# Seven of the attention's probability copies on ScalarE in place of VectorE

**Trace summary.** The page is one execution under the profiler, slowest core; times in us unless marked ns, Lnnn a source line. Parts: engine busy times, 40 slices in busy tenths (PEclk is TensorE's granted clock), DMA queues, the critical chain, the costliest instruction groups (busy, mean ns, idle before and its releaser), DMA issues.

```text
span 1647.3 us, 32088 instructions; the slowest of 8 cores (1616.2 to 1647.3 us)
## 1 busy us (share of the span) xinstructions
PE 1485.2 (90%) x12020; PEld 874.6 (53%) x12020; DVE 601.8 (37%) x1492; ACT 446.0 (27%) x971; POOL 151.8 (9%) x189
## 2 busy tenths in 40 slices
PE   2356999998799989799999999999999999999984
PEld 1134888555655776554444444444444444444663
DVE  0043035446865346511012422423423323323457
ACT  2343123346665457611321011010010010010134
POOL 1000023101110000010000000000000000000033
PEclk9986889997599999899999999999999999999997
DMA  9999877889996659596354444453354444545259
GB/s 205 228 165 159 165 128 115 128 132 143 165 157 103 128 136 182 197 164 108 64 102 77 75 84 73 77 103 65 65 103 77 74 83 76 98 82 114 42 71 148
DMA packets 107701, 191.82 MB, mean 116 GB/s; under 512 B 10352, under 2 KB 27616, under 8 KB 107552
## 3 DMA queue, kind: packets, MB, share of 16 engines
q0 software_dynamic: 79936, 152.58, 58.2%
q1 hardware_dynamic: 27616, 37.20, 7.6%
HBM read 317.12 MB, written 18.31 MB: 204 GB/s over the span
## 4 chain that ended last, share of the span: by engine, by line
PE 79%; DMA 12%; DVE 4%; issue 3%; ACT 2%; POOL 0%; DVEq 0%; ACTq 0%; SPq 0%; POOLq 0%
PE ps L1521 29%; PE ps L1509 27%; DMA ring<-wada_u 8%; PE ps L1284 8%; PE ps L1421 5%; PE ps L1292 4%; DMA xc<-xT 2%; DMA fring<-wff_u 2%; PE ps L1196 1%; PE ps L1356 1%; PE ps L1534 0%; DVE S L715 0%; PE ps L1403 0%; DVE PTs L737 0%; PE ps L1381 0%
## 5 line engine op out<-in xcount | busy, mean ns | idle before, releaser
L1521 PE MATMUL ps<-HID,fring 128*128 128x512 bf16 (+3 forms) x3200 | 485.3, 313 | 0.0
L1521 PEld LDWEIGHTS ps<-HID,fring 128*128 128x128 bf16 x3200 | 253.7, 98 | 223.0
L1509 PE MATMUL ps<-MTA,fring 128*128 128x512 bf16 (+2 forms) x1600 | 272.1, 313 | 7.6 <-DMA fring<-wff_u 5.9
L1509 PE MATMUL ps<-GU,fring 128*128 128x512 bf16 (+2 forms) x1600 | 270.2, 312 | 0.0
L1131 ACT ACTIVATE rl<-ps 128x512 f32<-128x512 f32 (+2 forms) x200 | 86.1, 458 | 662.3 <-PE ps L1509 661.3
L873 DVE TENSOR_TENSOR ACC<-ps,ACC 128x512 f32<-128x512 f32 (+2 forms) x352 | 173.4, 516 | 237.9 <-PE ps L1521 237.0
L819 DVE TENSOR_TENSOR HID<-rl 128x512 bf16<-128x512 f32 (+2 forms) x192 | 93.0, 512 | 357.0 <-ACT rl L1131 357.0
L1509 PEld LDWEIGHTS ps<-MTA,fring 128*128 128x128 bf16 x1600 | 126.1, 98 | 123.5 <-issue 11.3
L1509 PEld LDWEIGHTS ps<-GU,fring 128*128 128x128 bf16 x1600 | 126.3, 98 | 116.3 <-issue 3.0
L1284 PE MATMUL ps<-ring,HT 128*128 128x256 bf16 (+1 forms) x1008 | 129.4, 298 | 2.2 <-ACT GU L960 2.2
L1284 PEld LDWEIGHTS ps<-ring,HT 128*128 128x128 bf16 (+1 forms) x1008 | 107.5, 108 | 22.8 <-issue 4.5
(11 more groups left out here) (207 smaller groups left out, 1209.1 us busy)
## 6 DMA issues: line engine op xcount, KB each, us to landing
fring<-wff_u POOLq DMA_DIRECT2D x64, 1024.0 KB, 8.8
ring<-wada_u POOLq DMA_DIRECT2D x40, 1024.0 KB, 16.4
ring<-win_u POOLq DMA_DIRECT2D x12, 1024.0 KB, 9.8
ring<-wout_u POOLq DMA_DIRECT2D x10, 1024.0 KB, 16.7
XT<-xT SPq DMA_DIRECT2D x16, 608.0 KB, 36.4
fring<-wada_u POOLq DMA_DIRECT2D x8, 1024.0 KB, 8.8
xc<-xT SPq DMA_DIRECT2D x16, 256.0 KB, 17.4
xc<-xT SPq DMA_DIRECT2D x32, 128.0 KB, 8.4
```

What stands on the lines that cost most here:

```text
L1509: i = e.matmul(ps[FBANK[(1, G)]][:, 0:n], w[:, kc, j % 2, :], tiles_of(MTA if kc < 8 else MTG, kc % 8, (o, n)), start=kc == 0, stop=kc == 15)
L1521: i = e.matmul(ps[FBANK[(2, G)]][:, 0:n], w[:, k8, (m % 4) * 128:(m % 4 + 1) * 128], HID[:, (g * 8 + k8) % 16, o:o + n], start=k8 == 0, st ...
```

**Timings so far.**

| | us |
|---|---|
| median of 3 runs (lowest to highest) | 1635.72 (1631.51 to 1636.25) |
| the profiled execution | 1649.66 |
| its span on the slowest core, core 3 | 1647.3 |
| spans of all cores | 1616.2 to 1647.3 |
| busy in the span: TensorE, VectorE, ScalarE, GpSimd | 1485.2, 601.8, 446.0, 151.8 |
| the copies of L737: first and last start, from the span's start | 391.8 and 519.0 |

**Task.**

```python
def sink_attend(q, k, v, bias, valid, sinks):
    logits = jnp.einsum('...qkgd,...jkd->...kgqj', q, k).astype(jnp.float32) * scale + bias
    logits = jnp.where(valid, logits, -1e30)
    m = jnp.maximum(jnp.max(logits, axis=-1, keepdims=True), sink)
    p = jnp.exp(logits - m)
    probs = p / (jnp.sum(p, axis=-1, keepdims=True) + jnp.exp(sink - m))
    return jnp.einsum('...kgqj,...jkd->...qkgd', probs.astype(v.dtype), v)
...
h = rmsnorm(x, g_pre_mix) * (1 + sc_m) + sh_m
q, k, v, gu, gv = jnp.split(h @ w_in, SPLITS, axis=-1)
attn_out = attend(q, k, v)
gmlp_out, v_rows = gmlp_spatial_gate(jax.nn.gelu(gu), jax.nn.gelu(gv), gmlp_w_s, gmlp_b_s, gmlp_v_gain)
merged = jnp.concatenate([rmsnorm(attn_out, g_attn_out), rmsnorm(gmlp_out, g_gmlp_out)], axis=-1)
x = x + gt_m * rmsnorm(merged @ w_out, g_post_mix)
h = rmsnorm(x, g_pre_ff) * (1 + sc_f) + sh_f
f = jnp.square(jax.nn.relu(h @ w_ff1)) @ w_ff2
x = x + gt_f * rmsnorm(f, g_post_ff)
```

**Patch.** ScalarE has the copy of the slots 1, 4, 7, 10, 13, 16 and 19 (`CPA`), right behind the exponentials of the step in which VectorE had it. Both engines that copy wait for the same events as before, and TensorE waits for the one whose copy it is. Two semaphores of early loads are merged into one.

```diff
+    CPA = [t_ for t_ in range(T_WO - 2) if t_ % 3 == 1]
+
+    def copied(e, t):
+
+        if t in CPA:
+            e.wait_ge(at_ca, CPA.index(t) + 1)
+        else:
+            e.wait_ge(at_cp, t + 1 - len([u for u in CPA if u < t]))
...
-        e.dma_start(out=blkm[0:64, :], in_=blkmask_d).then_inc(ld_mrep, 16)
-        e.dma_start(out=mrep[0:64].rearrange("p a b -> p (a b)"), in_=mrep_d).then_inc(ld_mrep, 16)
+        e.dma_start(out=blkm[0:64, :], in_=blkmask_d).then_inc(ld_ws, 16)
+        e.dma_start(out=mrep[0:64].rearrange("p a b -> p (a b)"), in_=mrep_d).then_inc(ld_ws, 16)
...
-        e.wait_ge(ld_ws, 32)
+        e.wait_ge(ld_ws, 64)
         e.tensor_tensor(WsT, wsT_f, tri.unsqueeze(1).broadcast_to([128, 8, 128]), ALU.mult).then_inc(ws_v, 1)
-        e.wait_ge(ld_mrep, 32)
...
-            else:
+            elif t not in CPA:
                 e.tensor_copy(pt, ptb).then_inc(at_cp, 1)
...
             if t < NS:
                 exps(t)
+            if t - 2 in CPA:
+                e.wait_ge(at_tr, t - 1)
+                if t >= 4:
+                    e.wait_ge(at_pv, t - 3)
+                e.activation(PTs[t % 2], ps[4].bitcast(BF16), AF.Identity).then_inc(at_ca, 1)
...
             if t >= 1:
-                e.wait_ge(at_cp, t)
+                copied(e, t - 1)
...
         def values(t):
             kind, qb, m = SLOTS[t]
-            e.wait_ge(at_cp, t + 1)
+            copied(e, t)
...
-        e.wait_ge(at_cp, NS)
+        e.wait_ge(at_cp, NS - len(CPA))
```

More of the change, by code:

```diff
@@ L241, in build_program @@
     ld_ring = [sem("ld_ring%d" % i) for i in range(4)]
-    ld_ws, ld_mrep, ld_vg, ld_row, ld_W0 = sem("ld_ws"), sem("ld_mrep"), sem("ld_vg"), sem("ld_row"), sem("ld_W0")
+    ld_ws, ld_vg, ld_row, ld_W0 = sem("ld_ws"), sem("ld_vg"), sem("ld_row"), sem("ld_W0")
     ld_kvc, ld_vn = sem("ld_kvc"), sem("ld_vn")
@@ L257, in build_program @@
                                                              sem("gm_rg"), sem("gm_gn"), sem("gm_tr"), sem("gm_cp"))
-    qs_v, kz_v, vz_v = sem("qs_v"), sem("kz_v"), sem("vz_v")
+    qs_v, at_ca, kz_v, vz_v = sem("qs_v"), sem("at_ca"), sem("kz_v"), sem("vz_v")
     at_qk, at_mx, at_ea, at_ex, at_es, at_nr = (sem("at_qk"), sem("at_mx"), sem("at_ea"), sem("at_ex"), sem("at_es"),
```

**Estimate beforehand.** VectorE was taken to set the pace where the change acts; 7 x 0.69 less 7 x 0.3, about 2.7 us, at the end of the twenty slots, 2 us of it at the kernel's end: 1633.7 us, range 1628 to 1640.

**Outcome.** Change in run time: +0.24%.

| | before | after |
|---|---|---|
| median of 20 runs, us | 1634.45 | 1638.07 |
| ratio after to before, 95% interval | | 1.0024 (1.0018 to 1.0031) |
| the profiled execution, us | 1649.66 | 1637.91 |
| its span on the slowest core, us | 1647.3 (core 3) | 1635.3 (core 5) |

The kernel is slower by 0.24%, about 3.9 us. Lines move: the transposes are L1369 after, VectorE's copy is L745, ScalarE's copy is L1069, and the output projection is L1434.

A forecast was written before the change was run, and what follows sets the result against it.

The forecast's parts named there:

- VectorE sets the pace in the first slots: First slots, two full stretches: VectorE busy 12.13 and 12.25 of 13 us, TensorE 11.06 and 10.28, ScalarE 9.26 and 9.25.
- ScalarE has room for seven copies: First slots: seven copies of 1004 ns give ScalarE 7.0 us more, fitting its 3.7 us idle in 13 over some 65 us.
- Giving back 0.3 us for each copy: First slots: ScalarE's longer, later-ending copy returns about 0.3 us of each 0.69 as a VectorE wait for TensorE.
- The sum: Twenty slots: 7 x 0.69 less 7 x 0.3, about 2.7 us, gained at their end.
- From the slots to the end of the kernel: After the twenty slots: 2 us of the about 2.7 us gained arrives at the kernel's end, 1633.7 us.
- faster slots would meet the transfers of the weights: Slots that run faster may meet 1 MB weight units, landing 14.4 and 19.6 us after issue; transfer share 1.07.
- The way to a slower kernel that the prediction named: Seven slots: late ScalarE copies start transposes, value products and next scores about 1 us later, 1643 us; chance of slower 0.08.

**Why the prediction was wrong.**

**The outcome and its main cause.** The prediction was 1633.7 us, a little faster; the kernel became slower by 0.24%, about 3.9 us. The measured 1638.07 us lies inside the stated range of 1628 to 1640 us, but that range was wide against the effect, and the direction was wrong. The main cause is the last of the seven copies. In the step just ahead of the output projection ScalarE starts it only when its exponentials are done, TensorE waits 1.00 us for it in place of 0.22, and the projection starts 4.04 us behind the exponentials in place of 3.13. TensorE also stays longer at half clock in the projection, 1.9 to 4.6 us into it in place of 0.2 to 1.4, so the first sixteen products take 5.56 us in the median of the cores in place of 3.99. Together that is 0.9 + 1.6 = 2.5 us. With that copy alone on ScalarE the kernel was slower by 0.16% (0.06 to 0.25), about 2.6 us; with only the copies of slots 1, 4, 10 and 16, in whose steps ScalarE has no eviction or square, no loss in time was seen (ratio 0.9997, 0.9985 to 1.0010); with only those of slots 7, 13 and 19, in whose steps it has one, the kernel lost 0.23%.

**VectorE sets the pace in the first slots: right, but not alone.** It is busy over 12 of 13 us, but the slots are a loop through three engines with one PSUM bank. Taking 0.69 us off VectorE only shortens the loop if the copy is handed over as early as before. With the copies of slots 1, 4, 10 and 16 alone on ScalarE, one row shows the trade: 0.69 us of copy gone, and 0.61 + 0.39 us of VectorE's waits for TensorE in their place.

**ScalarE has room for seven copies: right on average, wrong in the steps that count.** Of the 3.7 us idle in 13 much is waits ahead of the exponentials, of 2.0 us in the last such step. The copy was not put into them but behind the exponentials. In the last such step ScalarE then has exponentials, copy and an eviction in a row, and it becomes the pace: 3.44 us from one step's exponentials to the next, 2.83 before. With that copy moved ahead of the exponentials, into the wait, the step took 2.54 us and no loss could be measured (ratio 1.0006, 0.9993 to 1.0019; the interval is too wide to rule out the 1.0016 of the copy behind them). The Trainium skill, "PSUM — Partial Sum Buffer", section "Engine vs sequencer instructions", states that ScalarE's queue is strictly first in, first out; the trace agrees, since the copy starts at 441.74 us, as the four exponentials end, though the transposes that it copies had ended at 438.86 us.

**Giving back 0.3 us for each copy: the step that failed.** The sum took 0.69 us off for each copy and gave 0.3 back, so that the slots were to end 2.7 us sooner. None of that came. Steps 3 to 14, with four of the copies, were to be 1.6 us shorter by the sum and became 1.2 us longer (39.66 us in place of 38.48; 38.49 and 38.37 in the two kernels that moved only the last copy), so about 1.0 us was given back for each copy and not 0.3. The 0.3 us is what the copy takes longer; that it also ends later because of its place was named but given no price of its own. That is the larger part: behind the exponentials it starts 1.63 us after they do, where VectorE's started 1.03 us after. On the core compared, TensorE's waits for copies rose from 5.4 to 10.0 us, nearly as much as the 4.8 us that VectorE was to gain. By the exponentials of step 21 little of this is seen, 72.5 us in place of 72.1, because step 18 has a wait of its own that varies by more. Behind the last copy it is seen in full, because the next thing there is bound by TensorE.

**From the slots to the end of the kernel: left out.** The sum let 2 of 2.7 us pass to the end and said nothing of TensorE's clock, although the half clock of the stretch was in its own rows. The clock's share in the first unit is shown: with two unread products in TensorE's wait and nothing else changed, the hand-over stayed late (4.00 us) and the first unit went back to 3.63 us. The loss in time was then 0.11% (0.02 to 0.21) in place of 0.24% (0.18 to 0.31), which points the same way, though the intervals overlap. The Trainium skill, "TensorE: Matmul & The Clock Gate", section "What's actually happening", says that the default is the throttled clock and that activity releases it; this run agrees. The prediction feared that faster slots would meet the transfers of the weights; the slots as a whole did not become faster, and TensorE's waits put down to them were 0.6 us at most on any core, before and after.

**The way to a slower kernel that the prediction named: right in kind, too large.** It let the transposes start about 1 us later in each of the seven slots, and gave 1643 us. Waits of that length are there, but a copy in the middle of the slots lengthened them by about 0.3 us, and in time only kernels with the last copy behind the exponentials were measurably slower.

**What stays open.** The last copy accounts for about 2.5 of 3.9 us. The rest may lie with the copies of slots 7 and 13, but the difference of 0.07% between the three copies and the last one alone is within their intervals; or with short drops of the clock some 72 us into the projection, which in the traces takes 175.4 us after in place of 172.1, 1.7 us more than its first unit explains. These drops are in five cores of the trace after and in none before, but also in traces of kernels that lost nothing. The two merged load waits were not tried alone; the kernel with four copies had them too and lost nothing that could be measured.

**What to carry to other kernels.**

Before a piece of work goes to the engine with more idle time, find the gap in that engine's own order where it would run, and who waits for its end; a share of busy time does not tell that. Work on an in-order engine is handed over as late as whatever stands ahead of it, so where that instruction itself waits, put the work ahead of it: the last copy, put there, was done within a wait that ScalarE had anyway. And look at what comes behind the changed stretch: here a wait of 1 us of TensorE just ahead of a dense stretch went with 1.6 us lost there, through the clock, and 0.9 us in its own place.

**What the runs showed of the hardware.**

Two products of 128x512 that nothing reads, put into a wait of TensorE of 1 us just ahead of the output projection, shortened the projection's first sixteen products from 5.56 to 3.63 us in the median of the cores, since on the cores read these ran at the full 2.4 GHz (granted clock 1.00) and not mostly at 1.2 GHz (0.63). On core 5, the clock rose 0.4 us into the output projection where TensorE's last wait ahead of it had been 0.22 us, and 4.2 us into it where that wait was 1.00 us; over all cores it rose 0.2 to 1.4 us into it before and 1.9 to 4.6 us into it after. The wait is not all that decides it: with only the copies of slots 1, 4, 10 and 16 on ScalarE, where the last hand-over is as early as before, the clock rose 2.2 and 4.0 us into the projection on two of the eight cores.
